# x's first half in two pieces, and the sums and the spread of its second half moved among the tiles of k = 7

## What was changed

The first half of x is loaded, squared and summed in two pieces of 256 tokens. The first piece's sums are made as rows, as before. The second piece is loaded behind k = 0's weights; its sums are made as columns between tiles of k = 0, its inverse roots go on the diagonal and are spread by a product, and ScalarE copies them to r_x. Of x's second half, the first two of four parts are issued ahead of k = 7's rows; its first two parts' squares are added in k = 6, its column sums stand ahead of tile 4 of k = 7 instead of tile 5, and its spread ahead of tile 6 instead of behind it. The diagonal for it is made before VectorE's sums over heads, as before, but behind the table that moved out of k = 6. There are fewer filling products at the start. The x that the host lays out follows the pieces.

```diff
...
-            def x_load(half, q):
-                sp.dma_start(xt[:, half, 2 * q:2 * q + 2, :], x_t[half, q]).then_inc(x_in[4 * half + q], 16)
+            def first_load(piece):
+                for j in range(2):
+                    n = 2 * piece + j
+                    sp.dma_start(xt[:, 0, 4 * j:4 * j + 4, piece_of(piece)[1]],
+                                 x_t[n].rearrange("p (k t) -> p k t", k=4)).then_inc(x_in[n], 16)
+            def second_load(q):
+                sp.dma_start(xt[:, 1, 2 * q:2 * q + 2, :],
+                             x_t[4 + q].rearrange("p (k t) -> p k t", k=2)).then_inc(x_in[4 + q], 16)
             sp.dma_start(pos_i, positions).then_inc(load, 16)
             params_load(0, load)
             sp.dma_start(const("identity"), consts[:, 0:P]).then_inc(load, 16)
-            for q in range(4):
-                x_load(0, q)
+            first_load(0)
             for k in range(NK):
+                if k == 1:
+                    first_load(1)
+                if k == NK - 1:
+                    second_load(0)
+                    second_load(1)
                 if k == 3:
...
                 sp.dma_start(w_slot[k % 3][:, :], w_kv[k]).then_inc(w_in[k % 3], 16)
-            for q in range(4):
-                x_load(1, q)
+            for q in (2, 3):
+                second_load(q)
             sp.wait_ge(shift_sum, 5)
...
-            def add_rows(b, first=False, last=False):
-                return pe.matmul(bank[7], ones[:, :], x_sq[:, b, :], start=first, stop=last)
+            def sum_rows():
+                take(7, x_std, 1)
+                for j in range(2):
+                    pe.wait_ge(x_folded, j + 1)
+                    sums = pe.matmul(bank[7][:, FIRST], ones[:, :], x_sq[:, 4 * j, FIRST], start=(j == 0), stop=(j == 1))
+                sums.then_inc(x_ssq, 1)
+            def sum_columns():
+                for b in (6, 7):
+                    take(b, x_std, 2)
+                for j in range(2):
+                    pe.wait_ge(x_folded, j + 3)
+                    for t in range(2):
+                        block = slice((2 + t) * P, (3 + t) * P)
+                        for k in (4 * j, 4 * j + 1):
+                            sums = pe.matmul(bank[6 + t][:, SUM:SUM + 1], x_sq[:, k, block], ones[:, 0:1],
+                                             start=(k == 0), stop=(k == 5))
+                sums.then_inc(x_ssq, 1)
+            def spread_second():
+                take(7, x_set, 1)
+                pe.wait_ge(x_diag, 1)
+                pe.matmul(bank[7][:, SECOND], ones[:, :], x_sq[:, 2, SECOND], start=True, stop=True).then_inc(x_spread, 1)
...
-            keep_busy(8)
-            take(7, x_std, 1)
-            pe.wait_ge(x_summed, 1)
-            add_rows(0, first=True)
-            keep_busy(2)
-            pe.wait_ge(x_folded, 3)
-            add_rows(4)
-            pe.wait_ge(x_folded, 4)
-            add_rows(6, last=True).then_inc(x_ssq, 1)
+            keep_busy(6)
+            sum_rows()
             keep_busy(6)
...
-            early = [p for p in PROJ[:N_FIRST] if p[1] < HT // 2]
-            late = [p for p in PROJ[:N_FIRST] if p[1] >= HT // 2]
-            keep_busy(10)
-            for piece, projections in enumerate((early, late)):
+            keep_busy(5)
+            def first_products(piece, tiles):
                 pe.wait_ge(h_lo[0], piece + 1)
-                for kind, s, b in projections:
+                for kind, s, b in tiles:
                     take_for(kind, s, b)
                     pe.wait_ge(w_lo, 1 if kind == "K" else 2)
                     three_products(bank[b], s, wk if kind == "K" else wv, 0)
+            first_products(0, PROJ[0:2])
+            sum_columns()
+            first_products(0, PROJ[4:5])
+            spread_second()
+            first_products(0, PROJ[5:6])
+            first_products(1, PROJ[2:4])
+            first_products(1, PROJ[6:N_FIRST])
             for k in range(1, NK):
                 pe.wait_ge(h_lo[0], k + 2)
                 for n, (kind, s, b) in enumerate(PROJ[:N_FIRST]):
-                    if k == NK - 1 and n == 5:
-                        take(7, x_std, 2)
-                        pe.wait_ge(x_summed, 4)
+                    if k == NK - 1 and n == 4:
+                        take(7, x_std, 3)
+                        pe.wait_ge(x_summed, 3)
                         for t in range(HT):
                             for block in range(2):
                                 sums = pe.matmul(bank[7][:, t:t + 1], x_sq[:, block, t * P:(t + 1) * P], ones[:, 0:1],
                                                  start=(block == 0), stop=(block == 1))
                         sums.then_inc(x_ssq, 1)
+                    if k == NK - 1 and n == 6:
+                        take(7, x_set, 2)
+                        pe.wait_ge(x_diag, 2)
+                        pe.matmul(bank[7], ones[:, :], x_sq[:, 2, :], start=True, stop=True).then_inc(x_spread, 1)
                     pe.wait_ge(w_lo, 2 * k + 1 if kind == "K" else 2 * k + 2)
...
-            take(7, x_set, 1)
-            pe.wait_ge(x_diag, 1)
-            pe.matmul(bank[7], ones[:, :], x_sq[:, 2, :], start=True, stop=True).then_inc(x_spread, 1)
             project(7)
...
-            def squares(half, q):
-                act.wait_ge(x_in[4 * half + q], 16)
-                if half:
-                    act.wait_ge(x_ssq, 1)
-                act.activation(x_sq[:, 2 * q:2 * q + 2, :], xt[:, half, 2 * q:2 * q + 2, :], ACT.Square
+            def first_squares(piece):
+                tokens = piece_of(piece)[1]
+                for j in range(2):
+                    act.wait_ge(x_in[2 * piece + j], 16)
+                    act.activation(x_sq[:, 4 * j:4 * j + 4, tokens], xt[:, 0, 4 * j:4 * j + 4, tokens], ACT.Square
+                                   ).then_inc(x_squared, 1)
+            def second_squares(q):
+                act.wait_ge(x_in[4 + q], 16)
+                act.wait_ge(x_spread, 1)
+                act.activation(x_sq[:, 2 * q:2 * q + 2, :], xt[:, 1, 2 * q:2 * q + 2, :], ACT.Square
                                ).then_inc(x_squared, 1)
-            def root(half):
-                act.wait_ge(x_ssq, half + 1)
+            def root_rows():
+                act.wait_ge(x_ssq, 1)
                 act.wait_ge(setup_dve, 1)
-                act.activation(std_c if half else r_x[:, 0, :], bank[7][:, 0:HT] if half else bank[7], ACT.Sqrt,
-                               bias=eps, scale=1.0 / D).then_inc(x_std, 1)
+                act.activation(r_x[:, 0, FIRST], bank[7][:, FIRST], ACT.Sqrt, bias=eps, scale=1.0 / D
+                               ).then_inc(x_std, 1)
+            def root_columns(n, columns, sums):
+                act.wait_ge(x_ssq, n)
+                if n == 3:
+                    act.wait_ge(x_diag, 1)
+                act.activation(std_c[:, columns], sums, ACT.Sqrt, bias=eps, scale=1.0 / D).then_inc(x_std, 1)
...
-            for q in range(4):
-                squares(0, q)
-            root(0)
+            first_squares(0)
+            root_rows()
             act.wait_ge(silu_mm, 1)
             act.activation(silu_rows[:, :], ps[0][:, :, :].rearrange("p a c -> p (a c)"), ACT.Copy).then_inc(silu_set, 1)
             split_w(0)
             high_h(0, 0, 0)
-            high_h(0, 0, 1)
+            first_squares(1)
+            root_columns(2, slice(2, 4), ps[3][:, :, SUM])
             second_half = {6: (0, 1), 7: (2, 3)}
...
             scale_column(1)
+            act.wait_ge(x_spread, 1)
+            act.activation(r_x[:, 0, SECOND], bank[7][:, SECOND], ACT.Copy).then_inc(x_set, 1)
+            high_h(0, 0, 1)
             for k in range(NK):
...
                 for q in second_half.get(k, ()):
-                    squares(1, q)
+                    second_squares(q)
                 if k == 4:
                     scale_gains()
             act.wait_ge(kva_in, 16)
             act.wait_ge(shift_sum, 6)
             act.activation(wkva_hi[:, :, :], wkva_raw[:, :, :], ACT.Copy).then_inc(kva_hi_done, 1)
-            root(1)
+            root_columns(3, slice(0, HT), bank[7][:, 0:HT])
...
-            for n in range(3):
+            for n in range(4):
                 less_turns(n)
-            for q in range(4):
-                if q == 1:
-                    less_turns(3)
-                    link(dve.tensor_scalar(ang_r, ang_r, PI_IN, -PI_IN, ALU.min, ALU.max))
-                elif q == 3:
-                    link(dve.tensor_scalar(ang_c, ang_r, np.pi / 2, None, ALU.add))
-                dve.wait_ge(x_squared, q + 1)
-                dve.tensor_tensor(x_sq[:, 2 * q, :], x_sq[:, 2 * q, :], x_sq[:, 2 * q + 1, :], ALU.add
+            def fold_pair(piece, j):
+                tokens = (FIRST, SECOND)[piece]
+                dve.wait_ge(x_squared, 2 * piece + j + 1)
+                return dve.tensor_tensor(x_sq[:, 4 * j:4 * j + 2, tokens], x_sq[:, 4 * j:4 * j + 2, tokens],
```

(68 more changed lines are left out.)

## What the kernel has to compute

```python
mod = jax.nn.silu(c) @ w_ada + b_ada
shift, scale, gate = jnp.split(mod, 3, axis=-1)
h = _rmsnorm(x, norm_gain) * (1.0 + scale[:, None, :]) + shift[:, None, :]
proj = h @ w_in
qa, ka, va, ga, qb, kb, vb, gb = jnp.split(proj, IN_SPLITS, axis=-1)
...
y = jnp.concatenate([ya * jax.nn.silu(ga), yb * jax.nn.silu(gb)], axis=-1) @ w_out
return x + gate[:, None, :] * y
```

## The kernel as it stood

| what | before |
| --- | --- |
| time, median of 3 runs | 228.29 us (226.86 to 231.37) |
| the profiled execution's own time | 228.12 us |
| its span, slowest core (6) | 226.2 us (cores 222.3 to 226.2) |
| busy: PE, DVE, ACT, POOL | 92%, 69%, 43%, 34% |
| chain that ended last: PE, DVE, ACT, DMA | 63%, 19%, 7%, 4% |
| first product of k = 0 begins | 22.59 us |
| TensorE's wait for the sum of the second half's squares | 0.7 us |
| ScalarE's copy of r_x, second half | 73.38 us, 0.61 us long |

### Its profile

The page is one execution under the profiler, slowest core; times in us unless marked ns, Lnnn a source line. Parts: engine busy times, 40 slices in busy tenths (PEclk is TensorE's granted clock), DMA queues, the critical chain, the costliest instruction groups (busy, mean ns, idle before and its releaser), DMA issues.

```text
span 226.2 us, 2751 instructions; the slowest of 8 cores (222.3 to 226.2 us)
## 1 busy us (share of the span) xinstructions
PE 208.3 (92%) x979; PEld 154.9 (68%) x979; DVE 155.1 (69%) x265; ACT 96.3 (43%) x179; POOL 77.7 (34%) x82
## 2 busy tenths in 40 slices
PE   0988859999889999999999999999998999999994
PEld 0948647776675799888888658645676667578763
DVE  2769999999898999996653213306777776568313
ACT  2365245845864553333321211207436536965100
POOL 0000000000000520999659857952208896400000
PEclk9999999999995599999999999999999999999998
DMA  2999999999900003000037319499991328800002
GB/s 56 292 325 334 325 332 340 324 327 306 314 20 0 0 3 93 0 0 3 0 119 254 94 56 272 190 244 293 339 363 57 93 71 189 347 0 0 0 3 93
DMA packets 8511, 36.59 MB, mean 162 GB/s; under 512 B 1201, under 2 KB 1841, under 8 KB 6706
## 3 DMA queue, kind: packets, MB, share of 16 engines
q1 hardware_dynamic: 8498, 36.42, 50.4%
HBM read 35.89 MB, written 0.52 MB: 161 GB/s over the span
## 4 chain that ended last, share of the span: by engine, by line
PE 63%; DVE 19%; ACT 7%; DMA 4%; issue 4%; SPq 1%; DVEq 0%; ACTq 0%
PE ps L414 8%; PE ps L416 8%; PE ps L415 8%; PE ps L586 7%; PE ps L662 6%; DMA xt<-in_x_t 4%; PE ps L495 3%; PE ps L576 3%; PE ps L615 3%; DVE wk L1100 2%; PE ps L520 2%; DVE wv L1100 2%; DVE h_a L1091 2%; PE ps L545 2%; DVE ada_raw L1065 2%
## 5 line engine op out<-in xcount | busy, mean ns | idle before, releaser
L1435 POOL TENSOR_TENSOR rot<-kn,tab_kb 128x256 f32<-128x256 f32 x8 | 7.0, 900 | 77.8 <-DVE kn L1172 77.8
L1450 POOL TENSOR_TENSOR gate_in<-gate_in,small 128x512 f32<-128x512 f32 x16 | 17.1, 1068 | 16.5 <-DMA gate_in<-in_w_gate 16.5
L1453 POOL TENSOR_TENSOR gate_row<-gate_row,gate_in 128x512 f32<-128x512 f32 x16 | 21.3, 1328 | 1.3
L414 PE MATMUL ps<-wk,h_a 128*128 128x512 f32 x32 | 13.3, 417 | 4.8 <-DVE wk L1100 2.9
L1158 DVE TENSOR_REDUCE stat<-sq 128x8 f32<-128x512 f32 (+1 forms) x7 | 4.7, 668 | 16.9 <-ACT sq L824 10.0
L1080 DVE SCALAR_TENSOR_TENSOR xt<-xt,small,r_x 128x512 f32<-128x512 f32 (+1 forms) x17 | 13.7, 813 | 1.6 <-ACT r_x L844 1.5
L414 PE MATMUL ps<-wv,h_a 128*128 128x512 f32 x32 | 14.1, 440 | 0.7 <-ACT r_x L844 0.7
L415 PE MATMUL ps<-wv,h_a 128*128 128x512 f32 x32 | 13.7, 427 | 0.0
L416 PE MATMUL ps<-wv,h_a 128*128 128x512 f32 x32 | 13.6, 426 | 0.0
L414 PE MATMUL ps<-wv,h_b 128*128 128x512 f32 x32 | 13.2, 413 | 0.0
L414 PE MATMUL ps<-wk,h_b 128*128 128x512 f32 x32 | 13.0, 408 | 0.0
(11 more groups left out here) (231 smaller groups left out, 573.6 us busy)
## 6 DMA issues: line engine op xcount, KB each, us to landing
xt<-in_x_t SPq DMA_DIRECT2D x8, 512.0 KB, 8.8
w_slot<-in_w_kv SPq DMA_DIRECT2D x8, 512.0 KB, 10.4
gate_in<-in_w_gate SPq DMA_DIRECT2D x16, 256.0 KB, 3.3
ada_raw<-in_ada SPq DMA_DIRECT2D x3, 1024.0 KB, 14.9
ada_more<-in_ada SPq DMA_DIRECT2D x2, 1024.0 KB, 14.7
ada_third<-in_ada SPq DMA_DIRECT2D x2, 1024.0 KB, 16.6
w_qb<-in_w_own SPq DMA_DIRECT2D x1, 2048.0 KB, 9.7
w_qa<-in_w_own SPq DMA_DIRECT2D x1, 2048.0 KB, 10.1
```

The lines of the kernel that those rows point to most:

```text
L414: pe.matmul(o, h_of(slot, 0, k), w[:, k, 0, 0:n], start=(k == 0), stop=False)
L1450: pool.tensor_tensor(gate_in[:, n % 2, :], gate_in[:, n % 2, :], silu_c[:, n // 2:n // 2 + 1].broadcast_to([P, CW]), ALU.mult).then_inc(ga ...
L1453: pool.tensor_tensor(gate_row[:, half], gate_row[:, half], gate_in[:, n % 2, :], ALU.add).then_inc(gate_sum, 1)
```

## On the chip

Run time went up by 2.8%.

The changed kernel took 233.91 us (233.43 to 234.74, 4 runs) beside 227.87 us for the kernel before: a ratio of 1.028, 95% interval 1.024 to 1.032. It is slower by 2.8%, and above the range of the prediction. (Medians are over all runs; ratios leave out executions in which some cores ran slower at a lower clock, as can happen to any kernel here.)

What follows compares the result with a forecast made beforehand. VectorE, beside full DMA queues, bounds up to about 62 us, then TensorE. Start 0 to -1 us, squares +0.5, stage end 2.7 + 1.9 = 4.6 us less, most reaching the end: 224.2 us, between 221.3 and 229.5.

Steps and rivals of the forecast that it cites:

- TensorE is busy afterwards, so most should reach the end: Behind the stage's end: most of the 4.6 us saved up to tile 7 of k = 7 should shorten the whole kernel.
- a gain of 4.6 us: End of the stage, on TensorE: 2.7 us from an earlier tile 7 together with 1.9 us from a full clock.
- 65.9 instead of 66.59 us: Behind k = 7: the second half's column sums start at about 65.9 us, with one addition of 1.24 us less there.
- The 0.5 us: Inside k = 6: the squares added there were counted as a cost of 0.5 us.
- The clock's loss that was to be won back: 72 to 79 us: if the clock stays full, ten matmuls of tile 7 get 0.19 us each back, 1.9 us.
- the 2.7 us: End of the stage: tile 7 of k = 7 starts at 71.3 us instead of 74.0, 2.7 us less.
- the 3.4 us of transfer: At the start: 1 MB of x instead of 2 MB ahead of the first weights, some 3.4 us, not expected to be kept.
- 0 to 1 us of gain: At the start: of the earlier first weights, 0 to 1 us was counted as kept.
- k = 7's rows as delayed by the loads: k = 7's rows stand behind 1 MB more of x on a full queue, a reason not to keep the start's gain.
- the strongest way to slower: At k = 0 the clock falls from waits and thin sums; k = 1 and 2 run slow, costing 4 to 5 us, about 231.

## Afterwards

### Why the prediction was wrong

**The main cause of the measured outcome is VectorE's order behind k = 7.** The change puts the second half's inverse roots ahead of the table for A's keys and the low part of A's weights, which the description of the change doesn't say and the forecast put at nothing. The roots wait for column sums that TensorE makes late, and VectorE takes its work in the order of the program, so it stood idle for 2.74 us and then had 0.67 + 2.20 us of work left that used to fill the wait. The second half's scaling began at 76.56 instead of 72.75 us (median of the cores); on the slowest core TensorE had no work to cover it and waited 3.4 + 0.7 us, and its first transposition began at 97.78 instead of 93.10 us (medians). With VectorE's old order put back and nothing else, in a changed kernel whose clock was held at full at k = 0 by more filling products, the time went from 233.75 to 229.96 us. With the end of the stage alone changed and x's first half as before, the ratio to the kernel before was 1.0127, and with the old order in it, on another chip, 1.0016.

Of the 4.7 us at the transposition (median of the cores), 1.3 stood already at the start of the roots, where the clock and the later additions act; 2.5 came between roots and scaling, and 0.9 behind the scaling, where some of VectorE's operations now fell beside GpSimd's and took longer (told in the last section).

**"TensorE is busy afterwards, so most should reach the end" was the step that failed worst.** The forecast followed TensorE through the spread and the copy to tile 7 and stopped there. VectorE makes the second half's rows and A's norms, and its next due time was close. Before the change, on the slowest core, the norms of A's keys ended at 93.57 us for a transposition that began at 95.69 us, a slack of 2.1 us:

```profile
92.95 0.62 DVE L1231 TENSOR_TENSOR kn_ka<-ps,stat 128x256 f32<-128x256 f32 x2
...
95.69 0.60 PE L520 MATMUL ps<-cst,kn 128*128 128x128 f32 x4
```

On the seven other cores TensorE already waited 0.6 to 0.9 us there, and began the transposition 0.1 us after the norms ended. By these rows a gain of 4.6 us on TensorE alone could not have been kept, and a delay on VectorE had to show.

**The sums did not start earlier.** Forecast was 65.9 instead of 66.59 us; in the changed kernel the median core's sums began at 68.32 us (before: 66.58). Moving one addition into k = 6 moves no work off VectorE, which sets the pace there too. The addition took 1.14 us where a table of 0.68 us had stood, and with the end alone changed the rows of k = 7, now behind 1 MB of x, made VectorE wait 0.5 us on the median core and up to 1.28 us. With the end alone changed, the median core's sums began at 67.06 us, and with the old order as well at 66.53 us. The 0.5 us put down for it was too small: with the end alone changed, k = 7's weights were ready 1.1 us later (63.70 against 62.63 us).

**The clock's loss that was to be won back belonged to few cores.** The forecast took 0.55 of full between 72 and 79 us from the page of core 6. Five of the eight cores had a mean clock of 1.000 in that execution, and two of the other three stood at 0.90 and 1.00 in this stretch. The median core began tile 7 at 72.38 us and the second half's first tile at 86.58 us, where core 6 began them at 74.02 and 90.2 us. After the change the clock was at 1.00 on every core between 72 and 79 us, as forecast, but the median core began tile 7 at 73.33 us. With only the end of the stage changed and the old order kept, the median core began the two tiles at 72.74 and 86.94 us: nothing was won. The 1.9 us for the clock, and most of the 2.7 us, were the loss of one core in one execution.

**The start went as forecast in kind, and worse in size.** The first product came 3.5 us earlier, as the 3.4 us of transfer suggested, and this was lost again, as forecast. But the forecast counted 0 to 1 us of gain, and VectorE began the sums for k = 2 at 29.71 instead of 27.98 us (median), 1.7 us late; with more filling products at k = 0 it was still 0.8 us late (28.79 us). The forecast named k = 7's rows as delayed by the loads; it was k = 1's rows, behind the second piece's 1 MB, that made VectorE wait, 1.0 to 2.8 us on every core and not at all before.

**What the forecast called the strongest way to slower, a clock that falls at k = 0, came about and was the smaller part.** On the slowest core it stood at 0.50 from 22.5 to 27.5 us, the lower of its two levels (1.2 against 2.4 GHz), after TensorE had gone through the single-column sums of the first scale, fewer filling products and a wait of 1.96 us; matmuls stood 0.43 us apart. With filling products in these waits it stayed at 1.00 on every core, which was worth 0.9% (from 1.0042 to 0.9953 of the kernel before, both with the old order). The forecast gave it 4 to 5 us and 231 us, a figure that neither 224.2 us nor the time before plus 4 to 5 us makes; measured it was about 2 us. With both the filling and the old order the kernel took 0.9953 of the time before: what is left of the change is a gain of 0.5%, about 1 us instead of the 4 forecast. The Trainium skill, "TensorE: Matmul & The Clock Gate", section "What's actually happening", describes a gate that gives half the clock when the array has been little used; these rows agree (0.50 without the filling, 1.00 with it).

**What stays open.** On the chip of the first timing the ratio was 1.028, on another 1.0193 (intervals that overlap). On the first one the profiled execution of the changed kernel ran at 0.81 from 45 to 65 us, and that of the kernel before at 1.00. The median core's sums began at 68.32 us at 0.81 and at 67.29 us on the chip where the same kernel ran at 1.00. That the 0.81 makes the difference in time was only argued.

### What to carry to other kernels

An operation that waits for another engine holds up all that stands behind it on its own: put it behind the work that is ready, unless what it feeds is more urgent than all of that work. Before counting a gain on one engine, read the next time at which each other engine must deliver, since the smaller slack is what can be kept (2.1 us on the slowest core here, nothing on the others). And a loss of clock on the page of the slowest core is to be looked up on the other cores before it is counted as something to win.

### What the runs showed of the hardware

A third figure of the granted clock, 0.81, held from about 40 to 65 us on all cores in the changed kernel on the first chip and, with a break near 57 us on cores 0 and 1 in two of them, in all four variants of the kernel profiled on a second. On a third chip the changed kernel ran the same products at 1.00. The Trainium skill, "TensorE: Matmul & The Clock Gate", section "Seeing it yourself", states a limiter on peak current that takes a whole die to 13/16 of the clock when three of its cores run dense matmuls. The figure agrees, 13/16 = 0.8125; that the load alone doesn't decide it is seen here, the changed kernel having run with it on one chip and without it on another. Nor did it go by whole dies: it lasted equally long on two neighbouring cores and not on the other two of their die (in the changed kernel 25.9 us on cores 0 and 1, 26.1 on 2 and 3, 27.7 on 4 and 5, 26.9 on 6 and 7), and in the two breaks cores 0 and 1 stood at 1.00 while 2 and 3 stayed at 0.81.

Four low parts of the second half took 4.36 us on VectorE after the change and 2.73 us before. After, GpSimd's second rotation began at 88.82 us, just ahead of them, and its work went on beside them to 92.39 us; before, it began at 90.53 us, behind them (slowest cores, first before, then after):

```profile
85.84 2.73 DVE L1091 SCALAR_TENSOR_TENSOR h_b<-xt,small,h_b 128x512 fp32r<-128x512 f32 x4
90.53 1.73 POOL L1435 TENSOR_TENSOR rot_late<-kn,tab_kb 128x256 f32<-128x256 f32 x2 [7.76 <-PE ps L509]
```

```profile
89.24 4.36 DVE L1158 SCALAR_TENSOR_TENSOR h_b<-xt,small,h_b 128x512 fp32r<-128x512 f32 x4
88.82 1.87 POOL L1504 TENSOR_TENSOR rot_late<-kn,tab_kb 128x256 f32<-128x256 f32 x2 [5.06 <-PE ps L550]
90.77 1.62 POOL L1508 TENSOR_TENSOR kn<-kn,tab_kb 128x512 f32<-128x512 f32 x1
```

With the old order they took 2.72 to 2.73 us again, and in every kernel with the new order two or three of the four took 1.2 to 1.8 us instead of 0.7 on every core. The Trainium skill, "SBUF — State Buffer", section "SBUF: two separate sides", states that a VectorE operation with two SBUF inputs and a GpSimd operation that reads SBUF contend for a port pair by an exclusive lock; the rows agree in kind, though no run moved GpSimd's work alone. Part of it comes back, as on core 0, where an operation on kn that took 1.5 us beside GpSimd's work before takes 0.7 us after: from the first scaling to the end of A's norms VectorE took 21.10 us after the change and 20.26 us before (medians).
